# An mLSTM stage with one projected operand in place of two, and its long sequence in chunks with carried states

### What is the reference?

```python
q = jnp.einsum('blhd,hde->bhle', a, w_q)
k = jnp.einsum('blhd,hde->bhle', a, w_k) * (MLSTM_DH ** -0.5)
...
# one direction; the reference steps in chunks of 64 with a carried state
s = jnp.einsum('bhtd,bhsd->bhts', qb, kb) * jnp.exp(d - m_t[..., None])
a = jnp.exp(inter - m_t)
num = jnp.einsum('bhts,bhsv->bhtv', s, vb) + a[..., None] * jnp.einsum('bhtd,bhdv->bhtv', qb, C)
den = jnp.sum(s, axis=-1) + a * jnp.einsum('bhtd,bhd->bht', qb, n)
h = num / jnp.maximum(jnp.abs(den), jnp.exp(-m_t))[..., None]
...
C = decay[..., None, None] * C + jnp.einsum('bhs,bhsd,bhsv->bhdv', wk, kb, vb)
n = decay[..., None] * n + jnp.einsum('bhs,bhsd->bhd', wk, kb)
```

### Which lines change?

The keys are no longer projected. The product of the query weights and the transposed key weights, with the scale, is made on the chip per head (`turn_weights` transposes the weights, `matrix` multiplies them, both split in high and low parts), `project` applies it to the activations in 6 groups, and `scores` takes the activations themselves as keys. The sample's 1024 tokens are cut in four chunks of 256: scores and weighted products are formed inside a chunk only, and what lies outside comes from a state per direction. For it the keys are transposed (`turn_keys`), scaled per token on ScalarE (`keys`), multiplied with the values (`update`, six per head), and summed with a decay (`first_state`, `state`); `faded` scales the projected queries for it, and `products` adds two fp32 products per block, direction and state. The prompt stays whole. At the end of `odd_front` the first head's matrix is made between the last groups. The gates of the last head (`oz_last`) are now loaded after the last scores, ahead of the output projection's first weights; before, they were loaded when the last projection was done.

```diff
+    def matrix(self, pe, out):
+        for k in range(2):
+            rows, cols = slice(k * P, (k + 1) * P), slice(k * MD, (k + 1) * MD)
+            for m in range(2):
+                pe.matmul(out[:, cols], self.wthi[:, 0, m, rows], self.wthi[:, 1, m, :], start=(m == 0), stop=False)
+                pe.matmul(out[:, cols], self.wtlo[:, 0, m, rows], self.wthi[:, 1, m, :], start=False, stop=False)
+                mm = pe.matmul(out[:, cols], self.wthi[:, 0, m, rows], self.wtlo[:, 1, m, :], start=False, stop=(m == 1))
+        return mm
+
+    def group(self, pe, g, out):
+        _, wc, tc = self.part(g)
+        for k in range(2):
+            pe.matmul(out, self.mhi[:, k, wc], self.ahi[:, k, tc], start=(k == 0), stop=False)
...
                 for n in range(6, NG):
+                    if n == NG - 2:
+                        cell_flip()
+                    if n == NG - 1:
+                        cell_product()
                     h, r = slot(n)
...
 def mlstm(nc, d, ahead, start):
 
-    SEGS = ((LP, LS // P), (0, LP // P))
+    NC, CW_ = LS // W256, W256
+    SEGS = [(LP + CW_ * j, 2) for j in range(NC)] + [(0, LP // P)]
...
+    NS_ = 2 * NC
+    chunk, G0, NG = start.CHUNK, start.G0, 6
+
+    blocks = [(seg, j) for seg, (_, nb) in enumerate(SEGS) for j in range(nb)]
+    TURNED = (0, 3, 1, 2)
...
+                def oz_last():
+                    cols = slice((MH - 1) * MD, MH * MD)
+                    for t in (slice(LP, T), slice(0, LP)):
+                        for x, name in enumerate(("za", "zb")):
+                            sp.dma_start(ozl[:, x, :, t], d[name][cols, t].rearrange("(a p) t -> p a t", p=P)).then_inc(ozl_in, 16)
...
+                        sp.wait_ge(s_mm, 8 * MH)
+                        oz_last()
                         sp.wait_ge(e_done, done_e[NH * MH])
-                        sp.wait_ge(p_done, np_)
-                        sp.wait_ge(md_done, 2 * NH * MH)
-                        sp.wait_ge(grp_done, 12 * MH)
+                        sp.wait_ge(al_done, 6 * MH)
+                        sp.wait_ge(d_mm, 12 * MH)
+                        sp.wait_ge(sv_done, 8 * MH)
+                        sp.wait_ge(qa_done, 8 * MH)
+                        sp.wait_ge(grp_done, NG * MH)
                         for i in range(ahead.loaded):
                             ahead.load(sp, i)
...
+                def keys(h, j):
+                    act.wait_ge(we_done, h + 1)
+                    act.wait_ge(x_mm, NC * h + TURNED.index(j) + 1)
+                    if h:
+                        act.wait_ge(d_mm, 12 * h)
+                    for dr in states_of(j):
+                        for n in range(2):
+                            i = 2 * (j - dr) + n
+                            act.activation(at[:, dr, i, :], at_ring("x", h, j)[:, n * MD:(n + 1) * MD], ACT.Copy,
+                                           scale=sm[:, 16 + 6 * dr + i:17 + 6 * dr + i]).then_inc(xa_done, 1)
+
+                def first_state(h, i):
+                    dr, _ = UPDATES[i]
+                    if h:
+                        act.wait_ge(o_mm, sample_over(h - 1))
+                    for m in range(2):
+                        act.wait_ge(d_mm, 12 * h + 2 * i + m + 1)
+                        act.activation(sv[:, dr, 0, m, :], at_ring("d", h, i, m)[:, 0:MD + 2], ACT.Copy).then_inc(sa_done, 1)
...
+                        root(h, 0)
+                        for g in range(NG):
                             evac(h + 1, g)
-                            if 2 <= g < 10:
-                                scaled(NH * h + g - 2)
+                            if g in (1, 2):
+                                exps(NH * (h + 1) + 5 + g)
+                            if g >= 2:
+                                scaled(NH * h + 2 * g - 4)
+                                scaled(NH * h + 2 * g - 3)
...
+                    _, m = divmod(g, 2)
+                    _, _, t = start.part(g)
+                    dve.wait_ge(eh_done, NG * h + g + 1)
+                    dve.tensor_tensor(ql[:, m, t], bank(h, g), qh[:, m, t].bitcast(F32), ALU.subtract).then_inc(el_done, 1)
...
+                def faded(h, g):
+                    i, m = divmod(g, 2)
...
+                    for dr, lo, hi in ((0, CW_ if i == 0 else 0, 512), (1, 0, 512 if i == 0 else CW_)):
+                        to = slice(t0 + lo - CW_ * (1 - dr), t0 + hi - CW_ * (1 - dr))
+                        dve.tensor_tensor(qa[:, dr, m, to], bank(h, g)[:, lo:hi], al[:, dr, t0 + lo:t0 + hi], ALU.mult).then_inc(qa_done, 1)
+
...
+                def state(h, i):
+                    dr, j = UPDATES[i]
...
+                        dve.wait_ge(sv_done, 8 * h + 4)
+                    dve.wait_ge(we_done, h + 1)
+                    decay = sm[:, 27 + at_:28 + at_] if dr == 0 else sm[:, 32 - at_:33 - at_]
+                    for m in range(2):
+                        dve.wait_ge(d_mm, 12 * h + 2 * i + m + 1)
+                        dve.scalar_tensor_tensor(sv[:, dr, at_, m, :], sv[:, dr, at_ - 1, m, :], decay, at_ring("d", h, i, m)[:, 0:MD + 2],
+                                                 ALU.mult, ALU.add).then_inc(sv_done, 1)
...
+                    for i in range(2, 6):
+                        state(h, i)
+                    for j in range(4):
...
+                    if h == 0:
+                        for g in range(4):
+                            faded(0, g)
...
-                        for g in range(12):
+                        for g in range(NG):
                             low(h + 1, g)
...
+                            if g < 4:
+                                faded(h + 1, g)
+                            if g >= 3:
+                                gated(NH * h + 2 * g - 6)
+                                gated(NH * h + 2 * g - 5)
...
+                def scores(h, i):
...
+                        seg, j = blocks[b]
+                        t0, w = SEGS[seg][0], width(seg)
+                        out = at_ring("s", h, i)[:, j * CW_:(j + 1) * CW_] if b < NS_ else at_ring("s", h, i)
+                        ks, qs = slice(t0 + j * P, t0 + (j + 1) * P), slice(t0, t0 + w)
+                        for k in range(2):
+                            pe.matmul(out, ahi[:, k, ks], qh[:, k, qs], start=(k == 0), stop=False)
+                            pe.matmul(out, ahi[:, k, ks], ql[:, k, qs], start=False, stop=False)
+                            mm = pe.matmul(out, alo[:, k, ks], qh[:, k, qs], start=False, stop=(k == 1))
+                    mm.then_inc(s_mm, 1)
...
+                def turn_keys(h, j):
...
+                        for k in range(2):
+                            t = LP + (2 * j + n) * P
+                            mm = pe.transpose(at_ring("x", h, j)[:, n * MD + k * P:n * MD + (k + 1) * P], a[:, k, t:t + P], ident[:, :])
+                    mm.then_inc(x_mm, 1)
+
...
+                    dr, j = UPDATES[i]
+                    if i == 0:
...
+                        free("d", h, i, m)
+                        for n in range(2):
+                            mm = pe.matmul(at_ring("d", h, i, m)[:, 0:MD + 2], at[:, dr, 2 * (j - dr) + n, m * P:(m + 1) * P], v[0][:, 2 * j + n, :],
+                                           start=(n == 0), stop=(n == 1))
+                        mm.then_inc(d_mm, 1)
...
+                def turn_weights(h):
...
-                        mm.then_inc(s_mm, 1)
+                            for k in range(2):
+                                mm = pe.transpose(at_ring("w", h, x)[:, m * MD + k * P:m * MD + (k + 1) * P],
+                                                  wraw[:, k, x * MD + m * P:x * MD + (m + 1) * P], ident[:, :])
...
+
...
                     h, b = divmod(g, NH)
                     seg, i = blocks[b]
-                    nb = SEGS[seg][1]
+                    nb, sample = SEGS[seg][1], b < NS_
+                    x, first = (0, 2 * seg) if sample else (1, 0)
...
+                        over = sample and 0 <= seg - 1 + dr < NC - 1
...
-                            mm = pe.matmul(pf[g % 2][:, dr, 0:MD + 2], pp[seg][j][:, at:at + P], v[seg][:, j, :],
-                                           start=(j == js[0]), stop=(j == js[-1]))
+                            mm = pe.matmul(out, pp[b - i + j][:, at_:at_ + P], v[x][:, first + j, :],
+                                           start=(j == js[0]), stop=(j == js[-1] and not over))
+                        if over:
+                            t = b * P - CW_ * (1 - dr)
+                            k = seg - 1 if dr == 0 else NC - 2 - seg
+                            for m in range(2):
+                                mm = pe.matmul(out, qa[:, dr, m, t:t + P], sv[:, dr, k, m, :], start=False, stop=(m == 1))
                         mm.then_inc(o_mm, 1)
 
...
                 for h in range(MH):
-                    for j in range(NH):
...
+                    for i in range(NC):
+                        scores(h, i)
+                        turn_keys(h, TURNED[i])
```

(156 more changed lines are left out.)

577 lines of the change are left out of this document (306 added, 271 removed).

### What did one profiled run look like?

How to read it: one execution, slowest core, us unless ns; L and a number is a source line. 1 busy time by engine, 2 the same in 40 slices (tenths; PEclk the granted TensorE clock), 3 DMA queues, 4 the chain that set the end, 5 groups by cost and what they waited for, 6 DMA issues and landing times. The chain is left out here.

```text
span 3430.4 us, 44543 instructions
## 1 busy us (share of the span) xinstructions
PE 3339.8 (97%) x16682; PEld 2770.3 (81%) x16682; DVE 1682.3 (49%) x3094; ACT 1438.4 (42%) x2515; POOL 665.3 (19%) x487
## 2 busy tenths in 40 slices
PE   7999999989799999999999999999999999999999
PEld 6788888867588888788788888888888888887887
DVE  4899999736665665511413232332323425556311
ACT  5233333243476666500325545445563234444200
POOL 4222212121211011033221110111112113331231
PEclk9999999999899999999999999999999999999999
DMA  4323333276511211543323232323322553333532
GB/s 131 90 81 103 92 91 92 84 224 226 152 39 40 57 45 39 165 128 105 126 78 110 90 117 78 124 73 96 92 90 77 199 172 101 117 113 111 177 94 65
DMA packets 431909, 367.29 MB, mean 107 GB/s; under 512 B 77016, under 2 KB 367576, under 8 KB 431696
## 3 DMA queue, kind: packets, MB, share of 16 engines
q1 hardware_dynamic: 346688, 270.83, 27.4%
q10 hardware_dynamic: 85008, 93.61, 7.8%
HBM read 237.39 MB, written 126.96 MB: 106 GB/s over the span
## 5 line engine op out<-in xcount | busy, mean ns | idle before, releaser
L2741 ACT ACTIVATE eow_w1raw<-of_ring 128x512 f32<-128x512 f32 x218 | 126.9, 597 | 392.1 <-PE of_ring L3130 390.1
L873 PE MATMUL ef_ring<-ef_hhi,ef_whi 128*128 128x512 f32 x720 | 288.7, 401 | 1.8 <-issue 1.0
L875 PE MATMUL ef_ring<-ef_hhi,ef_wlo 128*128 128x512 f32 x720 | 281.3, 391 | 0.0
L874 PE MATMUL ef_ring<-ef_hlo,ef_whi 128*128 128x512 f32 x720 | 281.0, 390 | 0.0
L399 POOL TENSOR_TENSOR ef_wlo<-ef_wraw,ef_whi 128x1024 fp32r<-128x1024 f32 x29 | 86.1, 2968 | 482.2 <-ACT ef_whi L448 482.2
L2960 DVE SCALAR_TENSOR_TENSOR of_state<-of_state,of_small,of_tv 128x256 f32<-128x256 f32 x64 | 56.1, 876 | 242.1 <-ACT of_tv L2803 240.1
L873 PEld LDWEIGHTS ef_ring<-ef_hhi,ef_whi 128*128 128x128 f32 x720 | 135.5, 188 | 41.4 <-issue 14.7
L510 ACT ACTIVATE ef_stage<-ef_ring 128x512 f32<-128x512 f32 x90 | 53.6, 595 | 266.2 <-PE ef_ring L875 266.0
L3806 PE MATMUL mh_pf<-mh_v,mh_pp 128*128 128x258 f32 x736 | 162.0, 380 | 0.0
L875 PEld LDWEIGHTS ef_ring<-ef_hhi,ef_wlo 128*128 128x128 f32 x720 | 135.4, 188 | 29.3
L874 PEld LDWEIGHTS ef_ring<-ef_hlo,ef_whi 128*128 128x128 f32 x720 | 135.8, 189 | 26.1
(11 more groups left out here) (620 smaller groups left out, 9414.3 us busy)
## 6 DMA issues: line engine op xcount, KB each, us to landing
of_wraw<-o_w_in SPq DMA_DIRECT2D x53, 512.0 KB, 3.8
ef_wraw<-e_w_in SPq DMA_DIRECT2D x29, 512.0 KB, 4.2
s_tmo<-eow_w1raw ACTq DMA_DIRECT2D x48, 256.0 KB, 2.3
ow_raw<-s_yt SPq DMA_DIRECT2D x18, 512.0 KB, 5.7
ow_raw<-o_w_out SPq DMA_DIRECT2D x16, 512.0 KB, 4.7
s_uc<-ef_stage ACTq DMA_DIRECT2D x24, 256.0 KB, 2.6
ef_ut<-s_uc SPq DMA_DIRECT2D x16, 384.0 KB, 4.1
s_za<-ef_stage ACTq DMA_DIRECT2D x24, 256.0 KB, 2.6
```

The lines of the kernel that those rows point to most:

```text
L873: pe.matmul(out, ah, hhi[:, f, tc], start=(f == 0), stop=False)
L874: pe.matmul(out, ah, hlo[:, f, tc], start=False, stop=False)
L875: mm = pe.matmul(out, al, hhi[:, f, tc], start=False, stop=(f == KT - 1))
L2741: act.activation(stage[i % 4][:, :], ring[i % 3][:, :] if i else start.first, func, scale=GK ** -0.5 if name == "q" else 1.0).then_inc(eva ...
```

### What were the times without the change?

| | before |
|---|---|
| median of 3 runs | 3437.48 us |
| the profiled execution, its own time | 3431.97 us |
| its span | 3430.4 us |
| TensorE busy | 3339.8 us (97%) |
| VectorE busy | 1682.3 us (49%) |
| ScalarE busy | 1438.4 us (42%) |
| GpSimd busy | 665.3 us (19%) |
| mean granted TensorE clock | 0.993 |

### What was predicted before the run?

The prediction took TensorE to bound the mLSTM stage: 60 us of work removed, less 18 us of waiting and 10 us in the last head, gives 32 us off, hence 3405 us, range 3375 to 3432.

### Faster or slower?

Faster: a run takes 1.0% less time than it did.

The kernel after takes 3399.91 us (median of 4 runs, 3398.99 to 3401.67) against 3437.71 us for the kernel before beside it: a ratio of 0.9895, 95% interval 0.9883 to 0.9907, 37.8 us less. Its profiled execution took 3399.88 us, with a span of 3398.3 us and a mean granted clock of 0.984 in place of 0.993. TensorE is busy for 3274.6 us in place of 3339.8 us, VectorE for 1674.6 us in place of 1682.3 us, and ScalarE for 1429.7 us in place of 1438.4 us.

What follows compares the result with a forecast made beforehand.

Steps and rivals of the forecast that it cites:

- 60 us of TensorE work removed: mLSTM stage: cheaper projections and scores take 15 us per head off TensorE, 60 us in all.
- 28 us given back: mLSTM stage: 18 us of waiting between sample and prompt products and about 10 us in the last head.
- the carried states cost as much fp32 work as the chunks save: Per head of the mLSTM stage: fp32 products take 39.9 us before and again 39.9 us after.
- The projections between sample and prompt products, 18 us predicted: 6 groups instead of 12; VectorE's splits, fading products and gating make TensorE wait 6 us per head, three times.
- Last head, 10 us predicted: Last head: 3.1 MB of gates now load before the next stage's first weights, costing about 10 us.
- The outcome on the other side: mLSTM stage: 256-column products cost 0.225 us, state chain stops TensorE 10 us more per head, clock falls: about 3445 us; slower 0.07.

### Why was the prediction right?

It foresaw 32 us less, 3405 us (3375 to 3432); measured were 37.8 us less, 3399.9 us. The mechanism and the direction were right. The two terms of its sum, 60 us of TensorE work removed and 28 us given back, were both too small, by some 22 and 17 us; that these nearly cancelled is luck, and the total is closer than its parts.

**The main cause: TensorE bounded the stage, and scoring the sample in chunks took work off it.** With the score products of the sample issued four times, so that they took as many columns as before, and nothing else changed, the kernel took 3469.4 us, 69.5 us more. VectorE's and ScalarE's busy time in the stage moved by less than 2 us in that run. Some 5 us of the 69.5 us are there because two products of 256 columns take 0.24 us and one of 512 columns 0.2265 us. What is left is still more than the 37.8 us that the change brought: without cheaper scores the change would have been slower than the kernel before by about 1%.

**The prediction held that the carried states cost as much fp32 work as the chunks save, and that was right.** The fp32 products have 736 records in both traces.

**60 us of removed work was too low.** For 256-column products, which the kernel before does not have in this stage, the prediction took 0.17 us between the bounds of 0.11 and 0.225 us; they start every 0.12 us. Transposes were priced by their busy time over their count, 0.19 us; eight in a row take 0.10 us each. With these, a head has 43.5 + 39.9 + 2.4 = 85.8 us before (192 products of 0.2265 us, 184 records, 24 transposes) and 13.6 + 39.9 + 7.2 + 4.8 = 65.5 us after (60, 184, 60 of 256 columns, 48): 20 us less per head, 81 us in all. The trace agrees: TensorE's busy time in the stage fell by 70.0 us (341.9 to 271.9 us), and by the estimate in the next paragraph the lower clock made what is left 11.9 us longer, so that 82 us of work at full clock are gone.

**28 us given back was too low as well.** Some 45 us went: TensorE stands for 38.7 us in the stage in place of 5.9 us, 32.8 us more, and the lower clock takes 11.9 us. That is an estimate: in each stretch of 4 us of the stage, TensorE's busy time times what the granted clock lacks of 1, summed; before, the clock was 1.00 in all of them. 82 us less 45 us are the 37 us by which the stage got shorter in the profiled executions.

- *The projections between sample and prompt products, 18 us predicted.* The place was right: three gaps of 4.0 us, 12.0 us of standing in all, and the lower clock behind them on top. The cause was half right: the prediction named VectorE with its splits and fading products behind the square root, and ScalarE's exponentials of the next head ended the gaps. Moving only ScalarE's exponentials away from there left the time at 3399.7 us, since VectorE then made TensorE wait; with the exponentials put last and the fading products cut to two columns, the waits fell from 13.3 to 4.4 us and the time to 3388.5 us, 9 to 12 us less. So two engines held this section side by side; the fading products were not cut alone, so their share is not shown. It also means that the other half of the change, one projection in place of two, was worth little on its own: with each projection group issued twice, 26 us of TensorE work, the kernel took 3404.9 us, 3 to 7 us more, and its interval overlaps that of the kernel after.
- *Last head, 10 us predicted.* Right: with the next stage's first weights loaded ahead of the 3.1 MB of gates, TensorE's wait there fell by 8.0 us and the time by 9 to 11 us, to 3388.5 us.
- *Not foreseen: the start.* TensorE waited 7.3 us for the first scores and 4.9 us for the first head's products. Before, seven projection groups of the first head stood between the front and the first scores; now one does, and the loads behind the stage's boundary are no longer covered: loading the normalisation's gain first shortened the first wait to 3.5 us, which then came from the next obstacle, the low part of the queries. The time fell by 3.2 us, not clear of its interval, and the stage by 4.6 us in the one profiled execution. The 4.9 us are no load: by the trace they ended when VectorE had done the first head's eight fading products, which no run tested.
- *The clock*, 11.9 us, which the prediction had only in its other outcome. In the 4 us in which TensorE started again after its gap of 7.3 us, the granted clock was 0.50, which is 1.2 GHz of 2.4; behind the first gap of 4.0 us it was 0.59 over 4 us. With the weights ahead of the gates the last head had waits of up to 1.6 us, and the clock stayed at 1.00 in the 20 us from 3080 us, in place of 0.74.

The outcome on the other side, 3445 us, had 256-column products as dear as 512-column ones and 10 us more of waiting per head for the chain of key transposes, scaling, updates and states. It failed at both: the products cost 0.12 us, and the waits in that chain came to 0.5 us in all heads, or 5.4 us with the first head's wait for the fading products. Only its fall of the clock came.

### What carries over to other kernels?

When the bounding engine loses a quarter of its work, price each section anew by all engines: where another engine is nearly level, the saving ends at its pace, as for the halved projections, of whose 26 us only 3 to 7 us are left. Work that is taken away had also covered loads at a stage's boundary; look for what is issued there and in which order, since the first transfer that the next engine in line needs must not stand behind megabytes that it needs later. When two engines hold a section in turn, a wait's label names only one, and taking one of them away can show nothing: here the label named VectorE, and moving ScalarE's work, which ended the wait, only uncovered VectorE's.

### What was not expected of the hardware?

A gap of TensorE cost more than its length: beside 32.8 us of new standing, the stage lost 11.9 us to a lower clock. These are stretches of 4 us of the kernel after around two gaps: length, busy time (records) of TensorE, its weight loads, VectorE, ScalarE and GpSimd, granted clock, DMA share, GB/s.

```profile
2816.00:2820.00 4.00, 0.00 (x0) 0.00 (x0) 2.22 (x4) 3.52 (x10) 2.16 (x4) 0.95 0.98 266
2820.00:2824.00 4.00, 2.28 (x10) 2.28 (x11) 0.36 (x1) 0.00 (x0) 2.41 (x4) 0.50 1.20 269
2824.00:2828.00 4.00, 4.00 (x27) 4.00 (x26) 1.71 (x7) 2.37 (x8) 0.00 (x0) 0.70 0.52 153
2828.00:2832.00 4.00, 4.00 (x34) 3.95 (x33) 2.56 (x10) 4.00 (x13) 0.00 (x0) 1.00 0.00 0
...
2884.00:2888.00 4.00, 0.32 (x2) 0.20 (x2) 3.88 (x8) 3.99 (x11) 0.00 (x0) 0.98 0.00 0
2888.00:2892.00 4.00, 4.00 (x16) 3.19 (x15) 2.67 (x9) 1.94 (x6) 0.00 (x0) 0.59 0.09 27
```

The clock is still 0.95 and 0.98 over the stretches in which the engine stands, and lowest when it starts again (in the last head's gap of 10.7 us it fell while the engine still stood, to 0.66 over 3088 to 3092 us): in the last row TensorE is busy for all of the 4 us at a clock of 0.59 and gets 16 records done, four short transposes among them. The Trainium skill, in "TensorE: Matmul & The Clock Gate", section "What's actually happening", says that the throttled clock is the default and activity releases it; the trace agrees, with 0.50 behind the gap and 1.00 again in the stretch from 2828 us.

A load of 1024 separate fp32 values landed 2.3 us after its issue at the latest when only the identity stood ahead of it, and 7.6 us after it behind two value loads and two broadcast loads. The Trainium skill, in "DMA: Bandwidth & Descriptors", section "Rules for kernel authors", advises against such transfers because each element becomes a descriptor. Here its place in the queue weighed more than its form.
